# FoX logits alternated with gate-projection halves, and dummy products before the router

### What does this kernel compute?

```python
z = rmsnorm(x, norm_mix_g[l]) @ w_in[l]                  # 256 x 1024 @ 1024 x D_IN
gates = sigmoid(z_gate)                                  # four gates, 256 x 1024 each
# FoX branch, four heads of 64, in blocks of 128 queries
logits = einsum('bqhd,bshd->bhqs', qb, kh) * d ** -0.5
logits = logits + fq[..., None] - fcum[:, :, None, :]    # forget-gate sums
logits = where(causal, logits, -inf)
o = einsum('bhqs,bshd->bqhd', softmax(logits), vh)
...
x = x + merged @ w_out[l]
# layer 1: router, then experts
logits = (rmsnorm(x) @ router); top-2 softmax; y += gate[:, e] * swiglu(t, w1[e], w3[e], w2[e])
```

### Which lines change?

Two of gate00's quarters, which were issued after the FoX logits, are cut into halves of six matmuls, and one half follows each of the four episodes of `fx_L`. The list of steps loses one `part:gate00`, and the step `gate00` finds nothing left. In `out_and_router`, three dummy products are issued before the wait for the third transposed piece, and one between the router's next part and the wait for `out1b`; they write a free bank that is not read.

```diff
-    "hi:gate01:0", "fx_L", "lo:gate01:0", "fx_N", "ds_score1", "part:gate00", "gate00", "ds_topk", "fx_T", ...
+    "hi:gate01:0", "fx_L", "lo:gate01:0", "fx_N", "ds_score1", "gate00", "ds_topk", "fx_T", ...
...
-        def tm_part(o, n0, kk, tt, at=0, width=512, first=True, last=True):
+        def tm_part(o, n0, kk, tt, ks=range(4)):
             is_split(n0 + kk)
-            for k in range(4):
+            for k in ks:
...
+        def half_quarter(l, step, second):
+            q = quarters[l, step]
+            kk, side = divmod(q, 2)
+            ep = step + "ab"[side]
+            if kk == 0 and not second:
+                begin(pe, l, ep)
+            ins = tm_part(bank(ep)[:, :], FIRST_OF[l, step], kk, side, range(2, 4) if second else range(2))
+            if second:
+                quarters[l, step] = q + 1
+                if kk:
+                    ins.then_inc(filled(ep), 1)
+                elif side:
+                    ins.then_inc(sem("piece_used"), 1)
+                if q == 3:
+                    pend[0] = 1
...
             pend[0] = 1
+            keep_busy(2, 3)
             pe.wait_ge(sem("xT_in"), 3)
             router_part(0, 1)
+            keep_busy(2, 1)
             drained(pe, l, "out1b")
             x_transposes(1, 1)
...
                     ins = causal(o, tt)
                 ins.then_inc(filled(f"fL{i}"), 1)
+                half_quarter(l, "gate00", i % 2)
```

More of the change, by code:

```diff
@@ L61 @@
     "z_rw0", "ds_dot0", "part:z_rw1", "ml_D", "ml_conv", "hi:gate00:0", "lo:gate00:0", "ml_in", "z_rw1", "ds_dot1", "part:gate00", "ml_qk", "part:gate00",
-    "hi:gate01:0", "fx_L", "lo:gate01:0", "fx_N", "ds_score1", "part:gate00", "gate00", "ds_topk", "fx_T", "part:gate01", "part:gate01", "fx_O", "ds_topk2", "ml_T", "gate01", "br0",
+    "hi:gate01:0", "fx_L", "lo:gate01:0", "fx_N", "ds_score1", "gate00", "ds_topk", "fx_T", "part:gate01", "part:gate01", "fx_O", "ds_topk2", "ml_T", "gate01", "br0",
     "ml_N", "ds_L", "gate10", "ml_Y", "part:gate11", "part:gate11", "ds_T", "gate11", "ds_O", "part:gate20", "ds_Y",
@@ L651, in fm_part @@
             return ins
-        def tm_part(o, n0, kk, tt, at=0, width=512, first=True, last=True):
+        def tm_part(o, n0, kk, tt, ks=range(4)):
             is_split(n0 + kk)
-            for k in range(4):
-                _, ins = parts(o, hparts(4 * kk + k, tsl(tt)), wparts(n0 + kk, k, 512, slice(at, at + width)),
-                               first and kk == 0 and k == 0, last and kk == 1 and k == 3)
+            for k in ks:
+                _, ins = parts(o, hparts(4 * kk + k, tsl(tt)), wparts(n0 + kk, k, 512, slice(0, 512)),
+                               kk == 0 and k == 0, kk == 1 and k == 3)
             return ins
```

### What does the profiler show before the change?

How to read it: one execution, slowest core, us unless ns; L and a number is a source line. 1 busy time by engine, 2 the same in 40 slices (tenths; PEclk the granted TensorE clock), 3 DMA queues, 4 the chain that set the end, 5 groups by cost and what they waited for, 6 DMA issues and landing times.

```text
span 1650.1 us, 34499 instructions
## 1 busy us (share of the span) xinstructions
PE 1598.5 (97%) x15540; PEld 1070.0 (65%) x15540; DVE 604.8 (37%) x1025; ACT 449.8 (27%) x700; POOL 31.9 (2%) x27
## 2 busy tenths in 40 slices
PE   6999999999999999999999999999999999899996
PEld 5977776799988987776856534565345643356532
DVE  4677776555644677776410110101101011010100
ACT  4554533453534554533300000001100010000110
POOL 0000030000000000030000000000000000000000
PEclk9989999999999999999999999999999999999999
DMA  7433412454654433413998999999999999999995
GB/s 283 162 110 138 153 53 103 155 195 164 251 191 169 158 122 132 151 53 113 427 389 347 392 429 428 424 426 425 428 427 427 424 426 427 428 425 425 426 426 227
DMA packets 41251, 472.74 MB, mean 286 GB/s; under 512 B 4560, under 2 KB 4560, under 8 KB 5648
## 3 DMA queue, kind: packets, MB, share of 16 engines
q1 hardware_dynamic: 40736, 468.86, 70.3%
q0 software_dynamic: 368, 1.65, 0.2%
HBM read 469.44 MB, written 1.05 MB: 285 GB/s over the span
## 4 chain that ended last, share of the span: by engine, by line
PE 85%; DMA 8%; DVE 4%; ACT 2%; issue 1%; SPq 0%; DVEq 0%; ACTq 0%
PE bank L617 72%; DMA pairs_high<-stream 7%; PE bank L1283 1%; PE bank L1352 1%; DVE ring_a_r L1836 1%; DVE arena L1836 1%; PE bank L1047 1%; ACT high_a L1476 1%; PE bank L958 1%; DMA smalls<-small 1%; PE bank L1039 1%; PE bank L697 1%; PE bank L867 0%; PE bank L898 0%; DVE arena L2207 0%
## 5 line engine op out<-in xcount | busy, mean ns | idle before, releaser
L617 PE MATMUL bank<-pairs_high,hsel 128*32 128x256 f32 (+1 forms) x4320 | 334.8, 408 | 2.4 <-DMA pairs_high<-stream 2.4
L617 PEld LDWEIGHTS bank<-pairs_high,hsel 128*32 128x32 f32 (+1 forms) x4320 | 159.0, 113 | 161.9 <-issue 78.8
L1836 DVE TENSOR_TENSOR ring_a_r<-ring_a,high_a 128x2048 fp32r<-128x2048 f32 x82 | 188.0, 2296 | 120.4 <-ACT high_a L1476 120.3
L1836 DVE TENSOR_TENSOR arena<-arena,bank 128x256 f32<-128x256 f32 (+2 forms) x122 | 44.5, 392 | 458.6 <-ACT arena L1748 445.8
L1476 ACT ACTIVATE high_a<-ring_a 128x2048 fp32r<-128x2048 f32 x82 | 157.1, 1916 | 124.7 <-PE bank L617 105.3
L617 PE MATMUL bank<-pairs_high,actT 128*32 128x256 f32 (+1 forms) x2048 | 164.8, 413 | 5.5 <-DMA pairs_high<-stream 5.5
L617 PE MATMUL bank<-hT_h,ring_a_r 128*128 128x256 f32 x592 | 167.4, 283 | 0.0
L617 PE MATMUL bank<-pairs_low,hsel 128*32 128x256 f32 (+1 forms) x1952 | 161.9, 415 | 0.3 <-DMA pairs_low<-stream 0.3
L617 PE MATMUL bank<-high_a,hT_h 128*128 128x512 f32 x384 | 157.1, 409 | 1.0 <-issue 0.8
L1748 ACT ACTIVATE arena<-bank 128x256 f32<-128x256 f32 (+1 forms) x84 | 26.2, 346 | 469.9 <-PE bank L617 469.9
L617 PE MATMUL bank<-high_a,hT_l 128*128 128x512 f32 x384 | 151.1, 394 | 0.0
(11 more groups left out here) (343 smaller groups left out, 1771.0 us busy)
## 6 DMA issues: line engine op xcount, KB each, us to landing
pairs_high<-stream SPq DMA_DIRECT2D x113, 2048.0 KB, 27.4
pairs_low<-stream SPq DMA_DIRECT2D x54, 2048.0 KB, 27.3
ring_a<-stream SPq DMA_DIRECT2D x107, 1024.0 KB, 4.8
pairs_low<-stream SPq DMA_DIRECT2D x2, 1024.0 KB, 35.9
consts<-const SPq DMA_DIRECT2D x1, 1079.0 KB, 7.1
resid<-x SPq DMA_DIRECT2D x1, 1024.0 KB, 4.9
y<-xn SPq DMA_DIRECT2D x2, 512.0 KB, 4.1
smalls<-small SPq DMA_DIRECT2D x1, 824.5 KB, 10.6
```

The lines of the kernel that those rows point to most:

```text
L617: ins = mm(o, lhsT, rhs, start=start, stop=stop)
L1836: return v.tensor_tensor(o, i0, i1, op)
```

### What were the times without the change?

| what | value |
|---|---|
| median of 3 runs | 1655.71 us (1652.32 to 1656.82) |
| span of the profiled execution | 1650.1 us |
| TensorE busy | 1598.5 us (97% of the span) |
| chain that ended last | TensorE 85%, DMA 8%, VectorE 4%, ScalarE 2% |
| granted TensorE clock, 101 to 113 us (FoX logits, layer 0) | 0.66 |
| granted TensorE clock, 602 to 614 us (FoX logits, layer 1, and after) | 0.72 |
| granted TensorE clock, 812 to 824 us (ranking, gather) | 0.74 |
| granted TensorE clock, 790 to 802 us (last projection) | 1.00 |
| DMA in 800 to 825 us | 427 GB/s, share 1.01 |
| DMA in 900 to 925 us | 335 GB/s, share 0.88 |
| one dummy product (line 697), median | 379 ns |

### What happened to the run time?

The edit hardly moved the run time (+0.34%).

| what | before | after |
|---|---|---|
| median, 5 runs each | 1655.71 us (1652.32 to 1656.82) | 1660.02 us (1659.54 to 1661.36) |
| ratio after to before, 95% interval | | 1.0034 [1.0021, 1.0046] |
| span of the profiled execution | 1650.1 us | 1657.5 us (its own time: 1659.54 us) |
| TensorE busy | 1598.5 us | 1597.7 us |

A forecast was written before the change was run, and what follows sets the result against it. The prediction took TensorE, running without a gap but at a lowered clock, as the bound. Its terms summed to minus 1 us, or plus 1.4 us if the clock falls anyway: about 1655 us, no change, range 1650 to 1660 us.

The forecast's parts named there:

- alternation keeps the clock up: FoX stretches, granted clock 0.66 and 0.72: at full clock TensorE would need 12.6 us from first logits to transposes.
- the transposes start no earlier than 16.4 us after the first logits: FoX: last logits come about 11.5 us after the first, then VectorE takes 4.9 us before the transposes start.
- the gain: FoX, first logits to transposes: 4.5 us in layer 0 and 3.1 us in layer 1 look free on TensorE.
- an idle wait of some 3.5 us: FoX, ahead of the transposes: TensorE idles for the probabilities, the gate's matmuls being already done.
- the FoX part neutral: FoX, both layers: transposes start 0.7 us earlier in layer 0 and 0.7 us later in layer 1.
- the unlikely case: FoX, slower end, chance 0.16: new idle waits drop the clock behind the transposes, some 3 us in each layer.
- the four dummies at the router: Router: they cost about 1.4 us ahead of the transposes; clock kept up through ranking and gather gives back some 2.5 us.
- the start of the first expert moves the end: Experts: the first expert is held by TensorE (DMA falls to 335 GB/s), so its start shifts the kernel's end.
- the strongest way to a slower end: FoX and router: clock drops behind both layers' transposes, some 3 us each, router's delay unpaid: 1662 us; slower had chance 0.16.
- the router's delay: Router: the four dummies' cost of about 1.4 us of TensorE ahead of the transposes.

### Why was the prediction wrong?

The main cause of the measured loss is the place of the gate's products. Put between the FoX episodes, they delay the last logits and leave TensorE nothing to do while VectorE and ScalarE make the probabilities. It waits 3.52 us in each layer, and the clock falls behind the wait. With the gate's halves between the episodes alone, and no dummies at the router, the kernel was 3.3 us slower (ratio 1.0020 [1.0011, 1.0029]). With the last of the two quarters put back behind the logits it was 2.3 us faster than before (0.9986 [0.9977, 0.9994]). With the router's dummies alone it was 2.1 us slower (1.0013 [1.0005, 1.0022]). The two parts of the change add to 5.4 us, and the ratio of the whole change, 1.0034 [1.0021, 1.0046], gives 5.6 us.

- That alternation keeps the clock up, but that the transposes start no earlier than 16.4 us after the first logits: right. The clock was 1.00 instead of 0.70 and 0.78, and the transposes started at 16.44 and 16.45 us.
- That the gain turns into an idle wait of some 3.5 us: right, 3.52 us twice. The prediction's own numbers give 3.8 us (16.4 less 12.6); TensorE's work took 12.9 us.
- That this makes the FoX part neutral, 0.7 us earlier in layer 0 and 0.7 us later in layer 1: this step failed. The sum ended at the start of the transposes, and the fall of the clock behind the wait was left to the unlikely case, at 3 us in each layer. It came in both layers, in the changed kernel and with the halves alone. In the changed kernel it cost 1.66 us each: 11.58 against 9.92 us for the transposes, the 24 products behind them, the FoX outputs and the next transposes. With 1.66 twice added to -0.7 and +0.7 us the sum is plus 3.3 us, near what the halves alone cost.
- A second term was missing. With the wait filled by nine dummy products the clock stayed at 1.00 and the same work was back at 9.92 us, yet this kernel was still 2.0 us slower than before (1.0012 [1.0004, 1.0021]). The fill's end put the transposes 0.2 us later than with the halves alone, and VectorE, held up by the late logits, let TensorE wait at a later split, which cost some 0.7 us in each layer. The prediction had not followed VectorE past the probabilities.
- That the four dummies at the router cost 1.4 us and give back some 2.5 us if the clock stays up through ranking and gather: the cost was 1.6 us, both in the changed kernel and with the dummies alone, and the return came out smaller. The clock held through the ranking in the changed kernel, and through most of it with the dummies alone, and was low in the gather instead. The ranking took 1.0 us less than before, 0.75 with the dummies alone, but the gather 0.4 and 1.2 us more. The stage took 1.0 us longer, with the dummies alone 2.1 us. The 0.60 and 0.38 us that the prediction took for a dummy are those of one of its two instructions.
- That the start of the first expert moves the end: right for this change, but not to the microsecond. From the experts' first product to the last of the kernel it is 820 us before and after, and 819 to 821 us over the six kernels.

The measured median, 1660.02 us, lies just outside the range of 1650 to 1660 us. What was called the strongest way to a slower end, 1662 us, is the way it took: the clock fell behind the waits in both layers, at about half the forecast cost, and the router's delay was not repaid.

The Trainium skill, on its page "TensorE: Matmul & The Clock Gate", section "What's actually happening", says that a monitor sets TensorE's clock by how busy the engine has been lately. The traces agree as far as the waits go: the granted clock went to the lower of its two levels, 1.2 GHz, around the waits of 3.5 us and stayed at 2.4 GHz where nine dummies filled them. They don't agree if busy is read as the profile counts it: before, TensorE was busy for the whole of the logits' stretch (17.12 of 17.12 us), and the clock was 0.70.

How the 3.3 us of the FoX part divide between clock and late logits is known from the rows of single executions only; the times of the kernels with and without the fill differ by 1.3 us, with overlapping intervals. Another way to a shorter wait is untested: VectorE's split of the next piece stands between the last logits and the scaling of the probabilities, and in the changed kernel holds the scaling up by some 1.1 us (an estimate: the last exponentials ended at 116.06 us, the scaling began at 117.12 us).

### What carries over to other kernels?

When work is moved ahead of a producer to raise the clock, follow the chain behind the producer: what it delays, and what then fills the time in which that work used to run. With one half less ahead of the last logits the transposes started 1.4 us earlier, the half's own time. With two halves between the episodes and the last quarter kept behind them the kernel was 2.3 us faster than before (ratio 0.9986 [0.9977, 0.9994]); with four halves, three of them ahead of the last logits, it was 3.3 us slower. Dummy products ahead of work on the path cost their time for certain (1.6 us at the router), and the clock they buy is not certain. In a wait they kept the clock at 1.00, and the median was 1.3 us lower than without them, with overlapping intervals.

### What did the runs show of the hardware?

With a wait of 2.1 us ahead of the transposes the clock stayed at 1.00 in both layers, while it fell around or behind waits of 3.5 us there, four times in four. That is no limit to be relied on: in the dense part of the changed kernel the clock also fell behind a wait of 1.84 us, and at the same place of the kernel with the halves alone it stayed at 1.00 behind one of 2.02 us. Nor is a wait needed: before, the clock was 0.70 and 0.78 in the logits' stretches, where the profile shows TensorE busy throughout.

The same code met the fall at different places: with the halves alone layer 1 ran its transposes and the work behind them in 12.72 us at a clock of 0.77, layer 0 in 11.53 us at 0.85. The router stage without dummies took between 21.5 and 22.9 us in single executions. A difference of 1 us in such a stage between two profiles is thus no evidence of a change.
